# A two-layer diffusion block on eight cores: the last down projection in three column parts, and the first attention loads of layer 1 moved

### What is the reference?

```python
# layer 1 (i == 1), mixer: windowed attention with a context prefix, and pooling
q, k, v, u = jnp.split(xn @ p['w_in'], _split_points(IN_WIDTHS_CD), axis=-1)
q = _apply_axial_rope(_rms_norm(_heads(q, ATT_Q_HEADS), p['q_g']), rope)
k = _apply_axial_rope(_rms_norm(_heads(k, ATT_KV_HEADS), p['k_g']), rope)
attn = _window_latent_attention(q, k, v, kc, vc, sink)
pool = _multiscale_pool(u, p['pool_w'], p['pool_scale'])
y = jnp.concatenate([attn, pool], axis=-1) @ p['w_out']
...
# feed-forward, 2048 -> 5632 -> 2048, and at the very end the final norm
h = h + gate2[:, None] * ((jax.nn.silu(hn @ w_gate) * (hn @ w_up)) @ w_down)
...
return _rms_norm(h, final_norm_g)
```

### Which lines change?

The last down projection runs over its eight weight tiles three times, for columns 0 to 512, 512 to 768 and 768 to 1024. The norm, the scaling and the stores follow these parts. The residual rows are still loaded in 32 pieces of 512 columns, and the two later parts share a piece.

In the projections of the second block of layer 1, the loads of the first band of keys and values, of the first pooling input and of the first queries are issued at item 10 instead of 20 items before the end, and wait for the stores of the first block only. The loads of the context's keys and values are issued at item 27. The buffers that hold v and u before their stores are moved from 23328 to 27088, clear of the first band's keys and values.

```diff
+SPLZ = [(0, 512), (512, 768), (768, 1024)]
...
-        self.TR = Projection(ko, place(23328, 256, 3, True), tr, tk, t5, sqh, kn, g.st_rk, g.st_rv)
+        self.TR = Projection(ko, place(27088, 256, 3, True), tr, tk, t5, sqh, kn, g.st_rk, g.st_rv)
...
+    def hz(self, si, d):
+
+        a, b = SPLZ[si]
+        return self.hres[d] if si == 0 else self.hres[KD + d][:, a - 512:b - 512]
...
-        for si, (a, b) in enumerate(spl):
+        for si, (a, b) in enumerate(SPLZ):
...
-                    if k + 4 < 2 * KD:
+                    if k + 4 < 2 * KD and si < 2:
                         self.add("ldres", l, tb, k + 4, ops=0)
-                    if si == 1 and d > 0:
-                        self.add("z_scale", d - 1, ops=1)
+                    if si > 0 and d > 0:
+                        self.add("z_scale", k - KD - 1, ops=1)
                     yield
             add1()
             self.add("z_sum", si, ops=3)
-            if si == 1:
-                self.add("z_scale", KD - 1, ops=1)
+            if si > 0:
+                self.add("z_scale", KD * si - 1, ops=1)
         for d in range(KD):
-            self.add("z_scale", KD + d, ops=1)
+            self.add("z_scale", 2 * KD + d, ops=1)
...
         if tb == 1:
-            def b1_loads():
+            def queue_all():
                 for k in range(4):
                     self.queue_store(f"Rko{k}")
                 for k in range(3):
                     self.queue_store(f"Rvb{k}")
+
+            def own_loads():
+                queue_all()
+                self.add("ldkw", 0, ops=0)
+                self.add("ldub", 0, ops=0)
+                self.load_qa(1, 0)
+
+            def c1_loads():
+                queue_all()
                 self.add("ldc1", ops=0)
-                self.add("ldub", 0, ops=0)
-                self.add("ldkw", 0, ops=0)
-                self.load_qa(1, 0)
-            items[-20]["pre"] = b1_loads
+            items[10]["pre"] = own_loads
+            items[27]["pre"] = c1_loads
...
         elif kind == "z_scale":
             k = st[1]
             si, d = divmod(k, KD)
-            a, b = SPL1[si]
-            if si == 0 or d % 2 == 0:
+            a, b = SPLZ[si]
+            if si < 2 or d % 2 == 0:
                 e.wait_ge(*g.fin.at(("z", k)))
                 e.wait_ge(*g.st_o[d % 4].now())
-                ins = io.dma_start(out=m.outT[128 * d:128 * d + 128, 1024 + a:1024 + b], in_=m.hres[k])
+                ins = io.dma_start(out=m.outT[128 * d:128 * d + 128, 1024 + a:1024 + b], in_=m.hz(si, d))
```

More of the change, by code:

```diff
@@ L714, in q_stored, with k_stored, tok_stored @@
         return self.last_of(its, lambda x: x.h % len(x.T.ko))
-    def k_stored(self, l):
-        return self.last_of([x for x in self.all_heads if x.l == l and x.gain == DC_QG + 1 + 2 * l],
+    def k_stored(self, l, ofs):
+        return self.last_of([x for x in self.all_heads if x.l == l and x.of in ofs and x.gain == DC_QG + 1 + 2 * l],
                             lambda x: x.h % len(x.T.ko))
-    def tok_stored(self, l, heads):
-        return self.last_of([x for x in self.all_toks if x.l == l and x.heads == heads], lambda x: x.v % len(x.T.vb))
+    def tok_stored(self, l, heads, ofs):
+        return self.last_of([x for x in self.all_toks if x.l == l and x.of in ofs and x.heads == heads],
+                            lambda x: x.v % len(x.T.vb))
     def aux_stored(self, b):
@@ L2043, in tensor_program @@
             e.wait_ge(*g.acc.at(("z", si, 15)))
-            ins = t.matmul(bank[4 + si], lhsT=m.one32, rhs=m.accl[0], start=True, stop=True)
+            n = SPLZ[si][1] - SPLZ[si][0]
+            ins = t.matmul(bank[4 + si][:, 0:n], lhsT=m.one32, rhs=m.accl[0][:, 0:n], start=True, stop=True)
             ins.then_inc(*g.ones.up(("z", si)))
@@ L2306, in scalar_program @@
             if d == 0:
-                if si == 1:
-                    e.wait_ge(*g.ones.at(("z", 0)))
+                if si > 0:
+                    e.wait_ge(*g.ones.at(("z", si - 1)))
                 dst = m.accl[0]
@@ L2312, in scalar_program @@
                     e.wait_ge(*g.acc.at(("z", si, d - 2)))
-                elif si == 1:
-                    e.wait_ge(*g.acc.at(("z", 0, 15)))
+                elif si > 0:
+                    e.wait_ge(*g.acc.at(("z", si - 1, 15)))
                 dst = m.accl[1 + d % 2]
-            s.activation(out=dst, in_=m.hres[it.i], func=AF.Square).then_inc(*g.sq.up(("z", si, d)))
+            s.activation(out=dst[:, 0:it.b - it.a], in_=m.hz(si, d), func=AF.Square).then_inc(*g.sq.up(("z", si, d)))
         elif kind == "z_sum":
             si = st[1]
-            a, b = SPL1[si]
+            a, b = SPLZ[si]
             e.wait_ge(*g.ones.at(("z", si)))
-            rstd(b - a, bank[4 + si], m.F[1][1].rs[:, a:b], ("z", si), m.dcol(DC_CD))
+            rstd(b - a, bank[4 + si][:, 0:b - a], m.F[1][1].rs[:, a:b], ("z", si), m.dcol(DC_CD))
         elif kind == "n1shift":
@@ L2728, in vector_program @@
             it = st[1]
-            h = m.hres[it.i]
+            h = m.hz(it.si, it.d)
+            k = it.i if it.si < 2 else KD + it.d
             e.wait_ge(*g.dense.at(it))
-            e.wait_ge(*g.hres[it.i % 8].at(it.i))
+            e.wait_ge(*g.hres[k % 8].at(k))
             e.wait_ge(*g.dmod.at((1, 5, 3)))
-            v.scalar_tensor_tensor(out=h, in0=bank[it.bank], scalar=m.mcol(1, 0, 5, it.d), in1=h, op0=ALU.mult, op1=ALU.add).then_inc(*g.res.up(it))
+            v.scalar_tensor_tensor(out=h, in0=bank[it.bank][:, 0:it.b - it.a], scalar=m.mcol(1, 0, 5, it.d), in1=h, op0=ALU.mult, op1=ALU.add).then_inc(*g.res.up(it))
             g.res.up(("z", it.i), 0)
@@ L2740, in vector_program @@
                 e.wait_ge(*g.acc.at(("z", si, d - 1)))
-            v.tensor_tensor(out=m.accl[0], in0=m.accl[0], in1=m.accl[1 + d % 2], op=ALU.add).then_inc(*g.acc.up(("z", si, d)))
+            acc, sq = (x[:, 0:SPLZ[si][1] - SPLZ[si][0]] for x in (m.accl[0], m.accl[1 + d % 2]))
+            v.tensor_tensor(out=acc, in0=acc, in1=sq, op=ALU.add).then_inc(*g.acc.up(("z", si, d)))
         elif kind == "z_scale":
@@ L2745, in vector_program @@
             si, d = divmod(k, KD)
-            a, b = SPL1[si]
+            a, b = SPLZ[si]
             e.wait_ge(*g.ln.at(("z", si, "e")))
             e.wait_ge(*g.res.at(("z", k)))
-            h = m.hres[k]
+            h = m.hz(si, d)
             v.scalar_tensor_tensor(out=h, in0=h, scalar=m.dcol(DC_GF + d), in1=m.F[1][1].rs[:, a:b], op0=ALU.mult, op1=ALU.mult).then_inc(*g.fin.up(("z", k)))
@@ L2832, in sync_program @@
             if k == 0:
-                for x in order.k_stored(0):
+                for x in order.k_stored(0, range(9)):
                     e.wait_ge(*x.T.st_ko[x.h % 2].at(x))
-                for x in order.tok_stored(0, True):
+                for x in order.tok_stored(0, True, range(9)):
                     e.wait_ge(*x.T.st_vb[x.v % 2].at(x))
@@ L2991, in sync_program @@
         elif kind == "ldc1":
-            for x in order.k_stored(1):
+            for x in order.k_stored(1, (0, 1)):
                 e.wait_ge(*x.T.st_ko[x.h % 4].at(x))
-            for x in order.tok_stored(1, True):
+            for x in order.tok_stored(1, True, (0, 1)):
                 e.wait_ge(*x.T.st_vb[x.v % 3].at(x))
@@ L3004, in sync_program @@
             j0, lo, hi = win(b)
+            if b == 1:
+                for x in order.tok_stored(1, False, (1,)):
+                    e.wait_ge(*x.T.st_vb[x.v % 3].at(x))
             if b == 0:
-                for x in order.tok_stored(1, False):
+                for x in order.tok_stored(1, False, (0,)):
                     e.wait_ge(*x.T.st_vb[x.v % 3].at(x))
@@ L3017, in sync_program @@
             nb = hi - lo + 1
+            if b == 0:
+                e.wait_ge(*g.dense.at([x for x in order.all_heads if x.l == 1 and x.of == 0][-1]))
+                for x in order.k_stored(1, (0,)):
+                    e.wait_ge(*x.T.st_ko[x.h % 4].at(x))
+                for x in order.tok_stored(1, True, (0,)):
+                    e.wait_ge(*x.T.st_vb[x.v % 3].at(x))
             if b == 1:
@@ L3087, in pool_program @@
             si, d = divmod(k, KD)
-            a, b = SPL1[si]
-            if si == 1 and d % 2 == 1:
+            a, b = SPLZ[si]
+            if si == 2 and d % 2 == 1:
                 e.wait_ge(*g.fin.at(("z", k)))
                 e.wait_ge(*g.st_op[d % 4].now())
-                ins = io.dma_start(out=m.outT[128 * d:128 * d + 128, 1024 + a:1024 + b], in_=m.hres[k])
+                ins = io.dma_start(out=m.outT[128 * d:128 * d + 128, 1024 + a:1024 + b], in_=m.hz(si, d))
                 ins.then_inc(*g.st_op[d % 4].up(k, 16))
```

### Where does the old version spend its time?

How to read it: one execution, slowest core, us unless ns; L and a number is a source line. 1 busy time by engine, 2 the same in 40 slices (tenths; PEclk the granted TensorE clock), 3 DMA queues, 4 the chain that set the end, 5 groups by cost and what they waited for, 6 DMA issues and landing times.

```text
span 6914.7 us, 105108 instructions; the slowest of 8 cores (6889.6 to 6914.7 us)
## 1 busy us (share of the span) xinstructions
PE 6448.6 (93%) x35426; PEld 3356.3 (49%) x35426; DVE 3874.4 (56%) x6809; ACT 2379.0 (34%) x3830; POOL 227.3 (3%) x278
## 2 busy tenths in 40 slices
PE   2899989999988999999999999998889999999998
PEld 1344433433334765765676775444434444444443
DVE  1666446666666752663672753546667446374563
ACT  1666158888863210111220112545542001110011
POOL 0000000000000000000000000000000000000000
PEclk9999999999998999999999999999999999999999
DMA  9552376344368677777657868665895564866758
GB/s 183 148 132 54 72 156 125 94 110 126 87 168 176 112 136 168 124 136 198 135 118 180 138 131 201 133 133 126 203 210 107 126 133 82 207 130 153 155 97 187
DMA packets 480571, 966.23 MB, mean 140 GB/s; under 512 B 48560, under 2 KB 155824, under 8 KB 472624
## 3 DMA queue, kind: packets, MB, share of 16 engines
q0 software_dynamic: 238496, 509.40, 44.1%
q1 hardware_dynamic: 222544, 431.76, 19.9%
q10 hardware_dynamic: 19008, 18.35, 0.8%
HBM read 1292.25 MB, written 174.46 MB: 212 GB/s over the span
## 4 chain that ended last, share of the span: by engine, by line
PE 84%; DMA 5%; DVE 3%; issue 3%; ACT 3%; SPq 1%; another core or an unknown queue 0%; DVEq 0%; ACTq 0%; POOL 0%; POOLq 0%
PE pair L2015 33%; PE pair L2030 19%; PE pair L1798 7%; PE pair L1889 6%; PE pair L1836 5%; PE pair L1849 4%; PE pair L1785 3%; PE pair L1801 2%; DMA arena<-w_mod 2%; ACT arena L2159 1%; DMA arena<-w_down 1%; PE pair L1754 1%; SPq L2860 1%; PE pair L1912 1%; DMA arena<-v 0%
## 5 line engine op out<-in xcount | busy, mean ns | idle before, releaser
L2015 PE MATMUL pair<-arena 128*128 128x320 bf16 (+2 forms) x14784 | 2365.1, 321 | 17.5 <-DMA arena<-w_gu 4.9
L2015 PEld LDWEIGHTS pair<-arena 128*128 128x128 bf16 x14784 | 1425.8, 97 | 955.8 <-issue 45.6
L2030 PE MATMUL pair<-arena 128*128 128x512 bf16 (+3 forms) x7040 | 1339.3, 352 | 24.9 <-DVE arena L2697 17.7
L2030 PEld LDWEIGHTS pair<-arena 128*128 128x128 bf16 x7040 | 682.8, 97 | 681.3 <-issue 38.8
L2159 ACT ACTIVATE arena<-pair 128x1024 bf16<-128x1024 f32 (+2 forms) x896 | 863.2, 1001 | 152.0 <-PE pair L1836 133.3
L2488 DVE TENSOR_TENSOR arena<-arena 128x1024 bf16<-128x1024 bf16 (+3 forms) x896 | 591.8, 662 | 368.0 <-ACT arena L2159 315.6
L2713 DVE SCALAR_TENSOR_TENSOR arena<-pair,arena 128x428 f32<-128x428 f32 (+3 forms) x320 | 198.6, 630 | 908.0 <-PE pair L2030 849.0
L2265 ACT ACTIVATE arena<-pair 128x320 f32<-128x320 f32 (+2 forms) x264 | 125.1, 474 | 1543.1 <-PE pair L2015 1543.0
L1798 PE MATMUL pair<-arena 128*128 128x512 bf16 (+3 forms) x2880 | 594.9, 360 | 18.3 <-DMA arena<-w_in 14.1
L1836 PE MATMUL pair<-arena 128*128 128x512 bf16 (+2 forms) x1792 | 529.4, 377 | 87.5 <-ACT arena L2159 68.4
L1889 PE MATMUL pair<-arena 128*128 128x512 bf16 (+1 forms) x2304 | 552.6, 376 | 10.6 <-DVE arena L2520 6.1
(11 more groups left out here) (127 smaller groups left out, 5557.2 us busy)
## 6 DMA issues: line engine op xcount, KB each, us to landing
arena<-w_gu POOLq DMA_DIRECT2D x88, 2048.0 KB, 15.7
arena<-w_down POOLq DMA_DIRECT2D x72, 1408.0 KB, 14.1
arena<-w_mod POOLq DMA_DIRECT2D x48, 2048.0 KB, 16.5
arena<-w_out POOLq DMA_DIRECT2D x36, 2048.0 KB, 22.4
arena<-w_in POOLq DMA_DIRECT2D x17, 2048.0 KB, 18.7
hT<-arena SPq DMA_DIRECT2D x32, 1024.0 KB, 15.9
arena<-x SPq DMA_DIRECT2D x56, 512.0 KB, 5.7
arena<-hT SPq DMA_DIRECT2D x48, 512.0 KB, 8.3
```

What stands on the lines that cost most here:

```text
L2015: ins = t.matmul(out, lhsT=A[:, k, :], rhs=B[k], start=j in (0, 1, 2, 6) and k == 0, stop=k == 7, skip_group_check=True)
L2030: ins = t.matmul(bank[it.bank][:, 0:n], lhsT=wt[:, f, it.c2 * 128:it.c2 * 128 + 128], rhs=fs.aT[f][:, it.a:it.b], start=f == 0, stop=f == 21)
```

### How long did it take before?

| | |
|---|---|
| time, median of 3 runs | 6925.42 us (6914.77 to 7950.6) |
| profiled execution, its own time | 6916.21 us |
| its span (slowest core) | 6914.7 us |
| spans of the 8 cores | 6889.6 to 6914.7 us |
| TensorE busy | 6448.6 us (93%) |
| VectorE busy | 3874.4 us (56%) |
| ScalarE busy | 2379.0 us (34%) |
| moved by DMA | 966.23 MB, mean 140 GB/s |
| chain that ended last | PE 84%; DMA 5%; DVE 3%; issue 3%; ACT 3% |
| feed-forward gate and up, L2015 | 2365.1 us busy, x14784 |
| down projections, L2030 | 1339.3 us busy, x7040 |

### What did the forecast say?

The prediction took transfers to bound both 256-column parts of the last down projection. Terms: 61 - 8 - 8 = 45 us slower on some 6920 us, so 6965 us, 8 times in 10 within 6925 to 6990 us.

### What happened to the run time?

Slower: a run takes 0.69% more time than it did.

The kernel after the change takes 1.0069 of the time of the kernel before, 95% interval 1.0046 to 1.0092: about 48 us more on some 6926 us. Measured again beside the experiments it was 1.0066 (1.0051 to 1.0081), with 6973.45 us in the profiled execution. In some executions of every kernel here the cores of one die, or of both, ran at a lower clock and longer; the ratios and medians leave such cores out.

The account below looks back on a forecast made before the run.

Parts of the forecast that it names:

- both narrow parts would be bound by transfers: Last down projection, parts of 256 columns: a tile takes 8.3 us of all engines, TensorE would need 4.85 us for it.
- the growth: Narrow parts of the last down projection: 144 to 151 us plus 5 us, against 84.0 us; put at 61 us longer.
- The allowance for tiles fetched ahead: Narrow parts: some data is fetched ahead, so 61 us was taken from a range of 60 to 72 us.
- the 14.5 tiles: Weight tiles the narrow parts still have to fetch, about 14.5, or 20.9 MB.
- The bytes: Narrow parts: weights 20.9 MB, residual loads 3.1 MB, stores 4.2 and 2.1 MB, 30.3 MB in all.
- the rate: Narrow parts: transfers at the 200 to 210 GB/s of the full stretch, giving 144 to 151 us.
- The time of a tile: Weights' queue: 39.85 MB with 55.2% of the engines over 415 us, so about 8.3 us of all engines per tile.
- The tail: After the last down projection: 24.0 us, 14.0 us of it VectorE, acts on 256 columns instead of 512; some 8 us shorter.
- The moved loads: Second layer's projections: spreading the loads shortens TensorE's 15.5 us wait behind a store of q; 8 us shorter.
- half of the wait: Second layer's projections: 8 us taken of 15.5 us, as the first moved loads can hold up stores at their new place.
- The way to the other side: Narrow parts: transfers reach over 330 GB/s, TensorE stays fed, both savings come in full (8 and 15 us): 6900 us.

### Why the sum held although each of its terms was off

**The main cause: re-read weights where the transfers were already full.** The change made the kernel 46 to 50 us slower because the last down projection fetches its weights once more. Cutting the last 512 columns in two makes each 1408 KB weight tile come in a third time, and lets TensorE use it for half as long. With the tiles' bytes cut to a quarter and every matmul left in place, the narrow parts took 87.6 us; with the full bytes they took 158.7 us, at a DMA share of 0.99. In the median core the last down projection grew by 240.7 - 168.2 = 72.5 us, and the quarter of the bytes took it back to 170.0. The forecast said that both narrow parts would be bound by transfers. That held.

**The size of this term was too small.** The forecast put the growth at 61 us. Its own terms, 30.3 MB at 200 to 210 GB/s and 5 us for the last tile, less the present 84.0 us, give 65 to 72 us and not the 60 to 72 us that it stated, so 61 lay below its own sum. The allowance for tiles fetched ahead, by which it chose the low end, was one too many, as the 14.5 tiles had already left those out. The bytes were right (29.5 MB were moved in 160 us), the rate was not: 185 GB/s. The rate was taken from the first half of the down projection, 200 GB/s at a DMA share of 1.04; in the narrow parts the share was 0.99. The time of a tile, 8.3 us of all engines, was taken from 415 us of mixed load and was low too. In the narrow parts the weights' queue moved 20.72 MB with 80.2% of the engines over 160 us, that is 8.9 us for a tile of 1.44 MB. In the wide part of the same execution it moved 11.17 MB with 83.0% over 83 us, which is 8.9 us as well. So a tile was not dearer because the parts were narrow; it took 8.9 us in both stretches with full engines.

**The tail was put 8 us shorter and came 5 us shorter** (24.7 to 19.5 us in the median of the cores). VectorE's scaling of the 16 pieces and the last store that GpSimd issues, on the slowest core before (first fence) and after (second); start, us, and in brackets what was waited for:

```profile
6897.24 10.69 DVE L2750 SCALAR_TENSOR_TENSOR arena<-arena 128x512 f32<-128x512 f32 x16 [3.21 <-ACT arena L2055]
6911.05 0.54 POOL L3092 DMA_DIRECT2D outT<-arena  x1 [0.94 <-DMA outT<-arena]
```

```profile
6956.32 6.42 DVE L2767 SCALAR_TENSOR_TENSOR arena<-arena 128x256 f32<-128x256 f32 x16 [1.67 <-ACT arena L2070]
6968.12 0.54 POOL L3118 DMA_DIRECT2D outT<-arena  x1 [0.33 <-issue]
```

From the last matmul of the projection to the end of the scaling it took 17.2 us before and 10.1 us after: this part shrank by 7 us, close to the 8 of the forecast. From there to the end of the span it took 6.8 us before and 9.1 us after. Half of the stores go through GpSimd's queue, each waiting for an earlier one to land, and the shorter scaling ran ahead of them: the last one was issued 5.4 us after its end, where it had been 3.1 us. The chain that ended last, from the first of these stores on, before and after:

```profile
6900.58 3.09 DMA outT<-arena
...
6904.22 2.98 DMA outT<-arena
...
6907.74 2.76 DMA outT<-arena
```

```profile
6961.56 2.38 DMA outT<-arena
...
6964.49 2.21 DMA outT<-arena
```

A store of half the bytes lands after 2.2 to 2.4 us instead of 2.8 to 3.1. The step that failed was to scale the tail with its columns: VectorE's part of it fell from 13.97 to 8.45 us, but the landing of a store shrank far less than its bytes.

**The moved loads were put at 8 us and gave 15.** With them moved alone the median core took 6895.8 us instead of 6910.6. The mechanism was as read from the waits: a store of q stood behind large loads in SyncE's queue, VectorE waited 18.3 us for its buffer, and TensorE 15.5 us for VectorE. The forecast took only half of the wait, in doubt whether the loads would hold up stores at their new place as well. That was the step that failed: TensorE's waits behind VectorE there came to 1.4 us. How long SyncE took to issue the loads shows why. Before, in the chain:

```profile
4634.70 6.15 SPq L2860
4640.90 2.15 SPq L2860
4643.09 6.91 SPq L2860
4650.11 13.55 DMA q<-arena
```

Three loads of queries took 15.2 us to issue: weight loads of 2048 KB had been issued at 4622.3 and at 4642.1 us, and the DMA engines were at 0.97 from 4626 to 4666 us. The store behind them landed 13.6 us later still. After the change the same band loads are issued from 4564.7 us on, and the next weight load only at 4588.4 us. Windows of core 4 there:

```profile
core 4: us, PE busy (x) PEld busy (x) DVE busy (x) ACT busy (x) POOL busy (x), PEclk, DMA share, GB/s
4553.00:4563.00 10.00, 10.00 (x54) 5.05 (x53) 3.28 (x6) 3.44 (x8) 0.00 (x0) 1.00 0.09 23
4563.00:4573.00 10.00, 10.00 (x55) 5.21 (x54) 3.95 (x8) 4.29 (x9) 0.00 (x0) 1.00 0.80 260
4573.00:4583.00 10.00, 10.00 (x55) 5.15 (x53) 3.58 (x7) 3.86 (x8) 0.00 (x0) 1.00 0.55 167
```

The engines stood at 0.09 before the loads, which then ran at 260 GB/s, and TensorE was busy for all of the 30 us. The issues from 4560 to 4620 us (KB each, median us to landing):

```profile
arena<-q SPq DMA_DIRECT2D x3, 512.0 KB, 9.6
...
arena<-kT SPq DMA_DIRECT2D x1, 640.0 KB, 4.9
arena<-v SPq DMA_DIRECT2D x1, 640.0 KB, 6.3
arena<-ud SPq DMA_DIRECT2D x1, 640.0 KB, 6.9
```

Before they had taken 21.1, 15.1, 19.4 and 14.3 us. That the move removes the stall is shown by the run in which only the loads were moved. That it does so because no weight load is under way there, and not because fewer loads are sent together, is read from these traces; no run moved the loads to another busy moment, so it is the likelier reading and not shown.

**The sum.** Forecast: 61 - 8 - 8 = 45 us. Measured in its terms: 72.5 - 5 - 15 = 52 us, and 46 to 50 us in the whole; the first is taken stage by stage over the cores of single executions, whose arrival at the last down projection differs by several us. The forecast put the parts 11 us too low, the tail saving 3 us too high, and the saving of the loads 7 us too low; the last error hid half of the other two. That the total came within 5 us was in part luck; the two mechanisms, the transfers in the narrow parts and the store behind the loads, were right.

**The way to the other side that was named,** a kernel no slower than before, wanted over 330 GB/s in the narrow parts. They got 185, less than the 200 of the stretch that the sum had used.

### What carries over to other kernels?

Before a loop over the columns is cut finer so that the tail gets shorter, ask which operand each part brings in again, and compare the transfer time of one tile with the TensorE time of one part: here 8.9 us of transfers for each 5.0 us of matmuls, where at 512 columns it had been about level. A tail of 25 us can give a few microseconds; one more read of all eight weight tiles cost 72. And, on the reading of these traces, a load is best issued at a moment in which the DMA engines are idle, above all where small stores that free buffers stand behind it in the same queue: moving six loads of one band some 65 us earlier, with the waits and buffers that this needs, was worth 15 us.

### What did the runs show of the hardware beyond that?

- With the DMA engines full in both stretches, the rate was 197 GB/s in the wide part (share 1.04) and 185 in the two narrow ones (0.99). Each landed weight byte is two bytes read from HBM: 20.72 MB landed is 41.4 MB read, in 160 us, for this core alone. The Trainium skill, "HBM Reference", section "Specifications (TRN2)", gives each core about 358 GB/s when both cores of an HBM domain stream. An estimate by that page: 41.4 MB of weights, and 8.65 MB of other traffic that HBM also serves, are 313 GB/s, 87% of that share. No run here tells whether HBM or the core's own engines set the limit.
- Small transfers were slowed by the weights. The output stores of 256 KB on SyncE's queue landed after 21.6 us in the narrow parts, and after 8.2 us with a quarter of the weight bytes; the residual loads after 25.1 and 10.9 us. This fits the Trainium skill, "DMA: Bandwidth & Descriptors", section "Queues, rings and completion order", by which each DMA engine takes a packet in turn from every queue that has work. The residual loads were late for VectorE, which waited 15.8 us for them in four waits, and behind two of these TensorE stood still for 7.5 us before the norm of the first narrow part, with its next weight tile already there. Whether that cost time of its own is not shown, as the DMA engines stayed full meanwhile. VectorE's waits for them, from 6790 to 6972 us:

```profile
DVE arena L2749 <- DMA arena<-hT: 15.8, 4, 6.8
```

- TensorE's granted clock fell in the narrow parts to 0.83 in the mean (1.00 is 2.4 GHz), after waits for the weights, and the 44 matmuls of a tile in the chain then took up to 7.7 us, where the last tile took 4.98. TensorE was busy 101.9 us for what took 81.7 us at 0.96. With the DMA engines at 0.99 throughout, that time most likely lay under the transfers, but no run separates the two: with a quarter of the bytes, the clock and the narrow parts came back together.
